# Five input tiles asked for at the start, spare matmuls in the head, and a new order of two groups of work

### What is the reference?

```python
h = rmsnorm(x, norm1_g)
proj = h @ w_in                                  # 1024 x 3584
q, k, v, g, bg, cg, xt = jnp.split(proj, splits, axis=-1)
qh = rotary(q, pos); kh = rotary(k, pos) * (RET_HD ** -0.5)
o, R_new = retention_chunkwise(qh, kh, vh, ret_state)
o_ret = jax.nn.silu(g) * groupnorm(o) * ret_gn_g
u = cg * xt
conv_y = sum(conv_w[j] * ext[:, j:j + L] for j in range(CONV_K))   # ext: state and u
o_conv = bg * conv_y
x = x + jnp.concatenate([o_ret, o_conv], axis=-1) @ w_out
h2 = rmsnorm(x, norm2_g)
x = x + (jax.nn.silu(h2 @ w_gate) * (h2 @ w_up)) @ w_down          # and a last rmsnorm
```

### What does the change do?

The load of norm1's row goes first in SyncE's queue, and all five x tiles of groups 0 and 4 are asked for there, one after the other, rather than two at the start and three as the first tiles are normed. After the second tile's turning TensorE does 8 spare products, whose result in pS nobody reads. FIRST and MIDDLE list their steps in a new order; in FIRST the first weight load (K0) now stands behind the first X0, that is, GpSimd issues it after the first tile's rstd.

```diff
+SPARE = 8
...
-FIRST = ("K0 Y0 K0 X0 Y0 X0 K0 Y0 K0 P0 X0 P0 X0 P0 Y0 Q0 K0 P0 K0 X4 Q0 Y4 Q0*2 K0 P4 Q0 K0 Q0 Q4 Q0 Q4 Q0 R0.00 K0 Q0 "
-         "R0.01 Q0 P1 R0.02 Q4 Q0*2 R0.03 R0.10 G4 Y1 X1 C0 Z4 G0 R0.11 P1 C0 G0 X1 G0*2 R0.12 R0.20 C0 R0.04 R0.13 C0*2 "
-         "R0.14 P1 Y1 R0.21 C0 R0.22 R0.30 X1 C0 Y1 C0 R0.31 C0*3 R0.23 R0.32 R0.24 X1 C0 P1 R0.33 Y1 ")
-MIDDLE = ("Qn Xm Qn {0} Qn {1} Pm {0} {2} Qn J4 Gn Rn.00 Gn Ym Rn.01 {2} Ym Gn {2} Xm Qn Bo Rn.02 Qn No Bo Rn.03 Bo Gn S4 "
...
+FIRST = ("X0 Y0 K0 P0 X0*2 K0 Y0 X0 K0 P0 K0 Y0 K0 P0 P1 Y0 K0 Q0 X4 P0 Q0 Y4 Q0*2 P4 Q0*3 Q4 K0 Z4 R0.00 Q0*3 R0.01 Q4 Q0 "
+         "R0.02 Q4 R0.10 G0 G4 K0 R0.03 Q0 C0 X1 G0 R0.11 Y1 G0 R0.12 Y1 X1 R0.20 C0 G0 K0 R0.04 C0 R0.13 R0.21 P1 C0 X1 "
+         "C0 R0.22 C0 Y1 P1 R0.30 R0.23 R0.14 R0.31 X1 C0*2 P1 C0*3 R0.32 R0.24 R0.33 Y1 C0 ")
+MIDDLE = ("Qn {2} Xm Qn {0} J4 Qn Pm Qn {1} {0} Ym Qn Rn.00 Bo Xm Gn Rn.01 Qn Gn Ym Rn.02 Gn {2} Rn.03 Bo {2} No Mo Bo Pm "
...
                     turn(("x", T[k]), 8, lambda a: hb0[:, a * 128:(a + 1) * 128])
+                    if T[k] == 1:
+                        turned_out(pe, ("x", 0))
+                        for _ in range(SPARE):
+                            pe.matmul(pS[:, :, :], lhsT=identb[:, :], rhs=h1T[0][:, 0:4, cols(0)], start=True, stop=True)
...
-                    if i == 0:
-                        load_x(2)
-                        load_x(3)
-                    elif i == 1:
-                        load_x(4)
-                        load_cs(2)
+                    if i == 1:
                         sp.wait_ge(w_in_in[BQ], 16)
...
+            sp.dma_start(out=g1b[0:1, :], in_=g1_d).then_inc(g1_in, 16)
             load_x(0)
             sp.dma_start(out=identf[:, :], in_=ident_d).then_inc(id_in, 16)
-            sp.dma_start(out=g1b[0:1, :], in_=g1_d).then_inc(g1_in, 16)
+            load_x(1)
+            load_x(2)
             load_cs(0)
-            load_x(1)
+            load_x(3)
+            load_x(4)
+            load_cs(2)
```

More of the change, by code:

```diff
@@ L43 @@
 LOAD_ORDER = (BQ, BK, BV, BG, BC, BX, BB)
-FIRST = ("K0 Y0 K0 X0 Y0 X0 K0 Y0 K0 P0 X0 P0 X0 P0 Y0 Q0 K0 P0 K0 X4 Q0 Y4 Q0*2 K0 P4 Q0 K0 Q0 Q4 Q0 Q4 Q0 R0.00 K0 Q0 "
-         "R0.01 Q0 P1 R0.02 Q4 Q0*2 R0.03 R0.10 G4 Y1 X1 C0 Z4 G0 R0.11 P1 C0 G0 X1 G0*2 R0.12 R0.20 C0 R0.04 R0.13 C0*2 "
-         "R0.14 P1 Y1 R0.21 C0 R0.22 R0.30 X1 C0 Y1 C0 R0.31 C0*3 R0.23 R0.32 R0.24 X1 C0 P1 R0.33 Y1 ")
-MIDDLE = ("Qn Xm Qn {0} Qn {1} Pm {0} {2} Qn J4 Gn Rn.00 Gn Ym Rn.01 {2} Ym Gn {2} Xm Qn Bo Rn.02 Qn No Bo Rn.03 Bo Gn S4 "
-         "Mo Rn.10 Pm No Bo Qn Rn.11 Xm Qn J4 Mo Rn.04 Bo Qn Rn.12 Ho Bo J4 Ho Pm S4 Rn.20 Rn.13 No Ym Mo Cn Bo*2 No Qn Ho "
-         "Rn.14 Rn.21 Xm S4 Qn*2 Rn.22 Mo Cn*2 Rn.30 Ho Cn J4 Rn.23 Rn.31 Cn Ym Cn Rn.24 Rn.32 Cn*4 Rn.33 Cn S4 Rn.34 Cn "
-         "Pm ")
+FIRST = ("X0 Y0 K0 P0 X0*2 K0 Y0 X0 K0 P0 K0 Y0 K0 P0 P1 Y0 K0 Q0 X4 P0 Q0 Y4 Q0*2 P4 Q0*3 Q4 K0 Z4 R0.00 Q0*3 R0.01 Q4 Q0 "
+         "R0.02 Q4 R0.10 G0 G4 K0 R0.03 Q0 C0 X1 G0 R0.11 Y1 G0 R0.12 Y1 X1 R0.20 C0 G0 K0 R0.04 C0 R0.13 R0.21 P1 C0 X1 "
+         "C0 R0.22 C0 Y1 P1 R0.30 R0.23 R0.14 R0.31 X1 C0*2 P1 C0*3 R0.32 R0.24 R0.33 Y1 C0 ")
+MIDDLE = ("Qn {2} Xm Qn {0} J4 Qn Pm Qn {1} {0} Ym Qn Rn.00 Bo Xm Gn Rn.01 Qn Gn Ym Rn.02 Gn {2} Rn.03 Bo {2} No Mo Bo Pm "
+         "Bo Gn Rn.10 Ho Qn Rn.11 Rn.04 Pm No S4 J4 Qn J4 Bo Xm*2 Mo S4 Ho No Ho Bo Rn.12 Ym Qn Rn.20 Mo Bo Rn.13 No Qn Cn "
+         "Bo Rn.21 Qn Rn.22 Rn.14 S4 Cn*2 Ym Rn.30 Qn Rn.31 J4 Cn*2 Mo Cn Rn.23 Cn Ho Rn.32 Cn*2 Rn.24 Rn.33 Cn*2 Pm Rn.34 "
+         "S4 Cn ")
 LAST = ("G3 Q3*2 G3 Q3 R3.00 Q3 A1 S4*2 L0 G3 Q3 A0 G3 R3.01 B2 S4 R3.02 Q3 B2 N2 R3.03 M2 B2*2 R3.10 N2 Q3 M2 R3.11 Q3 "
```

### What did one profiled run look like?

How to read it: one execution, slowest core, us unless ns; L and a number is a source line. 1 busy time by engine, 2 the same in 40 slices (tenths; PEclk the granted TensorE clock), 3 DMA queues, 4 the chain that set the end, 5 groups by cost and what they waited for, 6 DMA issues and landing times.

```text
span 848.3 us, 13745 instructions; the slowest of 8 cores (846.6 to 848.3 us)
## 1 busy us (share of the span) xinstructions
PE 810.7 (96%) x4512; PEld 419.8 (49%) x4512; DVE 368.2 (43%) x700; ACT 214.3 (25%) x438; POOL 174.1 (21%) x288
## 2 busy tenths in 40 slices
PE   2797999999999999999999999999999999999996
PEld 1354466555555544444455554444444465564552
DVE  1535776894786568442323223122422332322323
ACT  3253434524432433121010110101211121211211
POOL 2651245515542544010010100000100100100001
PEclk9999899999999999999999999999999999999998
DMA  9999746744756869988899797760320140320301
GB/s 189 172 185 187 193 89 194 217 112 103 234 150 94 144 177 172 205 188 199 126 219 216 120 224 161 120 182 18 110 90 1 50 124 2 93 57 25 125 2 74
DMA packets 107497, 113.31 MB, mean 134 GB/s; under 512 B 34531, under 2 KB 89315, under 8 KB 107430
## 3 DMA queue, kind: packets, MB, share of 16 engines
q1 hardware_dynamic: 64598, 72.33, 31.8%
q0 software_dynamic: 37936, 26.74, 24.8%
q10 hardware_dynamic: 4896, 13.37, 4.1%
HBM read 95.84 MB, written 35.72 MB: 155 GB/s over the span
## 4 chain that ended last, share of the span: by engine, by line
PE 90%; DVE 3%; issue 2%; POOL 1%; DMA 1%; ACT 1%; DVEq 0%; POOLq 0%; ACTq 0%; SPq 0%
PE pb L467 64%; PE pb L632 19%; PE pb L586 2%; PE pT L484 1%; DMA xr<-x 1%; PE pb L475 1%; DVE hb L827 1%; ACT on L658 1%; PE pO L557 0%; DVE Ccp L810 0%; DMA g1b_sb<-g 0%; POOL grstd L1033 0%; PE pO L560 0%; PE pI L563 0%; DVE u L885 0%
## 5 line engine op out<-in xcount | busy, mean ns | idle before, releaser
L467 PE MATMUL pb<-h2T,gu 128*128 128x384 bf16 (+1 forms) x1760 | 326.2, 347 | 0.0
L467 PEld LDWEIGHTS pb<-h2T,gu 128*128 128x128 bf16 x1760 | 172.2, 98 | 152.0
L968 DVE TENSOR_TENSOR aT<-pb,sgg 128x384 bf16<-128x384 f32 (+1 forms) x110 | 67.2, 611 | 229.3 <-PE pb L467 225.9
L753 ACT ACTIVATE sgg<-pb 128x384 bf16<-128x384 f32 (+1 forms) x110 | 58.6, 532 | 314.9 <-PE pb L467 305.3
L467 PE MATMUL pb<-h1T,w_in 128*128 128x512 bf16 x512 | 118.7, 383 | 0.0
L632 PE MATMUL pb<-wdnB,aT 128*128 128x512 bf16 x476 | 103.6, 379 | 0.0
L975 DVE TENSOR_TENSOR xr<-pb,xr 128x512 f32<-128x512 f32 x68 | 47.0, 692 | 107.5 <-PE pb L632 107.5
L1019 POOL TENSOR_SCALAR ms<-ss 128x1 f32<-128x1 f32 x50 | 11.3, 226 | 392.1 <-ACT junk L645 391.2
L467 PE MATMUL pb<-w_in,h1T 128*128 128x512 bf16 x384 | 90.4, 383 | 0.0
L467 PEld LDWEIGHTS pb<-h1T,w_in 128*128 128x128 bf16 x512 | 49.0, 99 | 54.2 <-issue 2.2
L632 PEld LDWEIGHTS pb<-wdnB,aT 128*128 128x128 bf16 x476 | 46.6, 98 | 55.8
(11 more groups left out here) (113 smaller groups left out, 606.7 us busy)
## 6 DMA issues: line engine op xcount, KB each, us to landing
xr<-x_s SPq DMA_DIRECT2D x34, 512.0 KB, 7.4
xr<-x SPq DMA_DIRECT2D x19, 512.0 KB, 6.5
x_s<-xr ACTq DMA_DIRECT2D x17, 512.0 KB, 3.9
x_s<-xr SPq DMA_DIRECT2D x17, 512.0 KB, 4.7
y<-xr SPq DMA_DIRECT2D x16, 512.0 KB, 2.6
xin<-x SPq DMA_DIRECT2D x14, 512.0 KB, 6.2
w_in<-w_in POOLq DMA_DIRECT2D x7, 1024.0 KB, 27.3
gu<-w_gate POOLq DMA_DIRECT2D x11, 512.0 KB, 10.1
```

What stands on the lines that cost most here:

```text
L467: ins = pe.matmul(bk[:, 0:N], lhsT=lhsT, rhs=rhs, start=(i == 0), stop=(i == len(chunks) - 1))
L753: act.activation(out=sgg[n % 2][:, 0:N], in_=bk[:, 0:N], func=AF.Silu).then_inc(free_sem(("f", g, fc, 0)), 1)
L968: dve.tensor_tensor(out=aT[:, a_slot(g, fc), 0:N], in0=bk[:, 0:N], in1=sgg[FO[g, fc] % 2][:, 0:N], op=ALU.mult).then_inc(free_sem(("f", g, ...
```

### How long did it take before?

| | |
|---|---|
| median of 3 runs | 850.5 us (849.86 to 850.85) |
| the profiled execution, its own time | 850.26 us |
| its span on the slowest core | 848.3 us |
| TensorE busy | 810.7 us (96%), 4512 matmuls |
| VectorE busy | 368.2 us (43%) |
| ScalarE busy | 214.3 us (25%) |
| GpSimd busy | 174.1 us (21%) |
| moved by DMA | 113.31 MB, mean 134 GB/s |

### Did it help?

About level: a run takes 0.21% more time than it did.

The changed kernel takes 852.13 us (median of 15 runs) against 850.32 us for the kernel before beside it: a ratio of 1.0021 with a 95% interval of 1.0013 to 1.0028. It is about 1.8 us slower. Runs in which one die of the chip showed a lower granted clock are left out of all ratios and intervals.

What follows compares the result with a forecast made beforehand. TensorE bounds the kernel, busy 810.7 of 848.3 us; head about 7 us and waits behind it 5, against 1 to 3 for weights, middle groups plus or minus 2: about 10 less, 841 us (834.5 to 848.5, 8 in 10).

Steps and rivals of the forecast that it cites:

- The head: Up to the first q product: x tiles asked for early bring it to about 21.5 at full speed, gaining about 7 us.
- Behind the head: TensorE's waits for masked scores and slow products behind them: scores listed earlier regain 5 of 9 to 10 us.
- Weights that TensorE would wait for: Counted against the gain: earlier conv products may wait 1 to 3 us for weights, with DMA engines filled to 80 us.
- The middle groups: The replanned middle groups, under the new MIDDLE order, are worth plus or minus 2 us.
- The other side: Weight loads issued 6.6 us later all land later, TensorE waits at each block, about 854 us; slower given 0.08.

### Why was the prediction wrong?

The forecast was 841 us, 9 us faster; the kernel became 1.8 us slower. Main cause: where 5 us more were expected behind the head, 2.9 of the 4.6 us that the head had won were lost again. The new order of FIRST puts the masks of tile 2's and 3's scores behind steps that wait for DMAs, and these DMAs took 13 us because the loads of the output weights ran beside them. With those two loads moved behind this place, and nothing else, the first of the DMAs took 3.7 to 7.0 us over the cores instead of 12.7 to 13.7, and group 1 began 7.3 us earlier; the kernel took 849.65 us. What turned the missing gain into a loss is the stretch behind FIRST, with groups 1 and 2: 2.1 us more on every core, against the 1.7 us of lead that were left at the end of FIRST. On the slowest core the lead was 0.9 us (group 1's first q product at 99.8 for 100.6), and its span came out 1.3 us longer.

**The head: 7 us less. Mechanism right, size off.** The early x tiles brought the third tile's turning from 24.0 to 18.8 us. The first q product was put at 21.5 us and at full speed; it came at 22.1 to 23.3 us, held back 0.8 to 3.8 us by the q weights. On four cores it ran at full speed (8 matmuls in 1.89 us), on the slowest core it took 3.57 us, half speed. At the sample tile's turning 4.6 of the 7 us were there (median 31.1 for 35.7). The prediction blamed the later issue of the weights; with their load issued at 1.94 us again they still landed at 22 to 23 us, and the time stayed at 851.99 us, so in this head the order of asking did not decide when they landed. The prediction also put about 21 us of TensorE's idle time ahead of its first q product; it was 18.2 us (24.8 less 6.6 busy), and the 2.3 us at the sample tile lie behind it. The sum of 7 us does not rest on this.

**Behind the head: 5 of 9 to 10 us regained. This is the step that failed.** The prediction counted on the scores' mask because the new list puts it ahead of the convolution's taps, and did not ask how early a step that still stood ahead of the mask could run: the norming of group 1's second tile, which waits until the first tile's transposing DMA has read the buffer. On the slowest core VectorE waited 11.71 us for it, and TensorE 6.9 us for VectorE, in place of 4.46 us. The mask came at 79.9 us, only 2.7 us earlier than before the change (82.6). The duration of that DMA could be read before the change: issued at 64.56 us it landed 13.3 us later, and cost nothing, since the step that needed it stood at 81.43 us. A step moved up in a list meets the latency that its old place hid. A second buffer took this wait of VectorE away, but the time stayed at 852.25 us: ScalarE waited until about 79 us for the next x tile, 5.7 us of which reached TensorE. Both are transfers in the same stretch. The 9 to 10 us themselves were put a little high: the 16 slow products took 5.24 us where 16 at full speed take 3.62 in the same trace, so with the small ones ahead of them they cost about 2.6 us and not 3.

The Trainium skill, "DMA: Bandwidth & Descriptors", section "Queues, rings and completion order", says that each DMA engine takes turns among the queues that have work for it, a packet at a time. The trace agrees in so far as the transposing DMA took 12.7 to 13.7 us over the cores while the output weights were being loaded and 3.7 to 7.0 us in the same place when they were not; the turns themselves no run here shows.

**Weights that TensorE would wait for, 1 to 3 us.** It met the q weights, in the head, by 0.8 to 3.8 us; no wait for the convolution's weights stands in the waits.

**The middle groups, plus or minus 2 us.** They cost 2.1 us, just beyond the margin: from group 1's first q product to the turning of the sample tile's convolution state, in the last group's list, 195.9 to 196.1 us instead of 193.8 to 193.9. With the loads and the spare products alone and both lists as before, the kernel took 848.97 us and that stretch 193.0 to 193.6; with the new MIDDLE added to that it took 853.85 us and the stretch 195.9 to 197.7. TensorE's waits for the gated retention output (2.0 us) and for the bank that holds v (0.7 us) are the new ones; in the changed kernel the two come to about 2.2 us. They can't be had back by putting the old MIDDLE behind the new FIRST: that took 853.14 us, with 3.0 us of waiting for the sample tile's q.

**The other side**, 854 us through weights that all land later, named the right side but not the way: TensorE waited for the q weights alone, and giving them their old place changed nothing.

The cores of the changed kernel lie further apart than before (846.3 to 849.6 us, 846.6 to 848.3), and they do so from the head on. On the four cores where the wait for the q weights was 2.1 to 3.8 us, the granted clock fell behind it (0.59 to 0.79 from 22 to 30 us) and the sample tile was turned at 31.5 to 33.2 us; on the four where it was 0.8 to 1.9 us, the clock stayed at 1.00 and the turning came at 30.1 to 30.7.

Moving the output weights' loads did not win all that group 1's early start promised, because at their new place the third transposing DMA of the group met them and took 13.2 to 15.4 us instead of 3.1 to 3.9; TensorE waited 0.5 to 2.7 us behind it. A place for these loads that meets neither was not tried.

### What carries over to other kernels?

When a step is moved up in an engine's order, read how long the transfer that it waits for takes, from issue to landing in that stretch, and follow what then stands behind it in the same engine. A gain in the head is worth what is left of it at the first place where a transfer, and not the moved engine, sets the pace; there, look for a load that nobody needs yet and move it out of the way, and read what it will run beside at its new place. Time the parts of a change apart as well as together: with the new loads and spare products alone the kernel took 848.97 us, a gain, with both new lists added 852.13, with only the new FIRST added 853.14 and with only the new MIDDLE 853.85 (the intervals of the last three overlap).

### What did the runs show of the hardware?

- A transposing DMA of 128x1024 bf16 took 12.9 us from issue to landing while weight loads were in flight and the DMA engines were at 90% or more, and 3.1 us at its quickest before 100 us in the same trace. Over the cores, moving two weight loads of 1 MB changed 12.7 to 13.7 us into 3.7 to 7.0 at one place and 3.1 to 3.9 into 13.2 to 15.4 at another.
- Behind the spare products the next turning ran at full speed (8 transpositions in 0.61 us instead of 1.01), but the product behind a wait of 3.2 us did not (8 matmuls in 3.57 us). On core 0, where that wait was 1.9 us, they took 1.89 us. The granted clock was 0.66 from 20 to 30 us on the first core (part of the time at the lower of its two levels, 1.2 of 2.4 GHz) and 1.00 on core 0.
- In the kernel before, the profile gives a granted clock of 1.00 from 20 to 30 us on core 7, where 8 matmuls took 3.36 us and the next 24 took 5.34. The trace's first clock record of that core is at 27.8 us; ahead of it the column had nothing to show the slow start with, and the durations did.
- After the same wait of 0.70 us the granted clock fell on one core (0.91 from 180 to 200 us) and held on another (1.00).
